# Second attention by pairs of heads with values stationary, and the convolution norm's variance by one-column products

### What does this kernel compute?

```python
def attend(q_nope, q_rope, k_nope, k_rope, v):
    s = (jnp.einsum('bqhd,bkhd->bhqk', q_nope, k_nope)
         + jnp.einsum('bqhr,bkr->bhqk', q_rope, k_rope)).astype(jnp.float32) * SOFTMAX_SCALE
    p = jax.nn.softmax(s, axis=-1).astype(v.dtype)
    return jnp.einsum('bhqk,bkhd->bqhd', p, v)

def conformer_conv(u, dw_w, dw_b, ln_g, ln_b):
    a, gte = jnp.split(u, 2, axis=-1)
    v = a * jax.nn.sigmoid(gte)
    v = dwconv(v, dw_w, dw_b)
    return jax.nn.silu(layer_norm(v, ln_g, ln_b))

def merge_groups(conv_out, attn_out, w_o, b_o):
    b, n = conv_out.shape[:2]
    cat = jnp.concatenate([conv_out, attn_out.reshape(b, n, N_HEADS * V_DIM)], axis=-1)
    return cat @ w_o + b_o
```

### Which lines change?

The exponentials of a pair of heads and two query tiles are gathered, turned, in `ET`. For each such group of four iterations, the values of one head (128 keys by 64) are the stationary side and 256 query columns move; the pair's two heads write the two halves of the partitions of one bank. The result comes out turned, features by queries, so it needs no turning later. The inverse sums are spread over rows (`rb2`), turned by TensorE, copied by ScalarE (`rt2`) and multiplied in by VectorE once for each pair of heads (128x512), followed by the split into high and low parts. The last group's products stand behind the channel sums. In the convolution norm the sums of squares are formed with the squares stationary and one column of ones moving; square root and reciprocal run on 128x4, and the result is spread, turned and read from PSUM. This work is placed between parts of wo2, whose weight units are reordered so that two feature tiles of the second half of the columns come before the convolution's tiles of the first half.

```diff
-        E2 = at("E2", V0 + 105 * KB, [P, 2, KEYS])
-        A2 = at("A2", V0 + 111 * KB, [P, 2, KEYS])
-        cl_t = at("cl_t", V0 + 105 * KB, [P, 6, SEQ])
+        E2 = at("E2", 24 * KB + 512, [P, 2, KEYS])
+        ET = at("ET", V0 + 93 * KB, [P, 2, 2, KEYS // P, SEQ // 2])
+        cl_t = at("cl_t", V0 + 93 * KB, [P, CC // P, SEQ])
+        OT = at("OT", 16 * KB, [P, HEADS // 2, SEQ])
+        rt2 = at("rt2", V0 + 8 * KB, [P, SEQ])
+        rb2 = at("rb2", V0 + 10 * KB, [P, NT, P])
...
-                            if tile_ready and k2 == 0:
+                            if tile_ready and k2 == first:
...
+                def pair_values(j, kts):
+                    p, half = j // 2, j % 2
+                    if kts[0] == 0:
+                        pe.wait_ge(a2_c, 4 * j + 4)
+                        if p and not half:
+                            pe.wait_ge(r2_copied, r2_copied_base + p)
+                            pe.wait_ge(a2_o, p - 1)
+                    for kt in kts:
+                        for s in range(2):
+                            hh = 2 * p + s
+                            m = pe.matmul(psum(6 + p % 2)[64 * s:64 * s + 64, half * 256:(half + 1) * 256], V2[:, kt, hh * VD:(hh + 1) * VD],
+                                          ET[:, j % 2, s, kt, :], start=(kt == 0), stop=(kt == 5))
+                    if kts[-1] == 5:
+                        m.then_inc(a2_pv, 1)
+                def rows_turned(bank):
+                    for t in range(NT):
+                        m = pe.transpose(psum(bank)[:, t * P:(t + 1) * P], rb2[:, t, :], ident[:, :])
+                    return m
+                def inverse_turned(p):
+                    pe.wait_ge(t_cat.scaled, t_cat.base + p + 1)
+                    if p:
+                        pe.wait_ge(a2_o, p)
+                    rows_turned(7 - p % 2).then_inc(t_cat.turned, 1)
                 for n in range(NI + 3):
                     if n < NI:
-                        hh, t = n // NT, n % NT
...
                         for kt in range(6):
                             m = pe.transpose(psum(4 + kt // 4)[:, (kt % 4) * P:(kt % 4 + 1) * P], E2[:, i % 2, kt * P:(kt + 1) * P], ident[:, :])
                         m.then_inc(a2_t, 1)
-                    if n >= 3:
-                        i = n - 3
-                        pe.wait_ge(a2_c, i + 1)
-                        if i >= 2:
-                            pe.wait_ge(a2_o, i - 1)
-                        for kt in range(6):
-                            m = pe.matmul(psum(6 + i % 2)[:, 0:VD], A2[:, i % 2, kt * P:(kt + 1) * P], V2[:, kt, (i // NT) * VD:(i // NT + 1) * VD],
-                                          start=(kt == 0), stop=(kt == 5))
-                        m.then_inc(a2_pv, 1)
-                pe.wait_ge(a2_o, NI)
+                    if 6 <= n < NI + 2:
+                        pair_values((n - 6) // 4, ((0, 1), (2,), (3, 4), (5,))[(n - 6) % 4])
+                    if n >= 11 and n % 8 == 3 and n < NI:
+                        inverse_turned(n // 8 - 1)
...
                 pe.wait_ge(cv_tap[0], 3 * CK)
                 pe.wait_ge(cv_tap[1], CK - 1)
+                pe.wait_ge(a2_c, NI)
                 for i in range(4):
-                    m = pe.matmul(psum(6), ones[:, :], Ca[:, i, :], start=(i == 0), stop=(i == 3))
+                    m = pe.matmul(psum(4), ones[:, :], Ca[:, i, :], start=(i == 0), stop=(i == 3))
                 m.then_inc(cl_sum, 1)
-                for k in range(4):
-                    if k >= 2:
-                        pe.wait_ge(t_cat.scaled, t_cat.base + k - 1)
-                    for t in range(NT):
-                        m = pe.transpose(psum(4 + k % 2)[:, t * P:(t + 1) * P], U[:, t, (4 + k) * P:(5 + k) * P], ident[:, :])
-                    m.then_inc(t_cat.turned, 1)
-                pe.wait_ge(cl_sq, 4)
-                for i in range(4):
-                    m = pe.matmul(psum(7), ones[:, :], cl_t[:, i, :], start=(i == 0), stop=(i == 3))
-                m.then_inc(cl_var, 1)
+                inverse_turned(3)
+                pair_values(7, range(6))
...
-                for c in range(2):
-                    token_chunk(UNITS["wo2"] + 4 * c, 4 * c, XH, XL, ready=cat_ready if c == 0 else None, last=4 if c else None)
-                chunk_by_tile(UNITS["wo2"] + 4, 4, 4, XH, XL)
+                def conv_rows(t):
+                    if t == 2:
+                        pe.wait_ge(cl_rs, 1)
+                        rows_turned(5).then_inc(cl_var, 1)
+                u = UNITS["wo2"]
+                token_chunk(u, 0, XH, XL, ready=cat_ready, last=2)
+                pe.wait_ge(cl_sq, 4)
+                for t in range(NT):
+                    for i in range(4):
+                        m = pe.matmul(psum(5)[:, t:t + 1], cl_t[:, i, t * P:(t + 1) * P], ones[:, 0:1], start=(i == 0), stop=(i == 3))
+                m.then_inc(cl_var, 1)
+                token_chunk(u, 0, XH, XL, ready=cat_ready, first=2, last=4, tile_ready=conv_rows)
+                token_chunk(u + 2, 4, XH, XL, last=2, tile_ready=lambda t: pe.wait_ge(cl_n, 4) if t == 1 else None)
+                token_chunk(u + 1, 0, XH, XL, ready=cat_ready, first=4)
+                token_chunk(u + 4, 4, XH, XL, first=2, last=4)
+                chunk_by_tile(u + 4, 4, 4, XH, XL)
...
+                def inverse_copied(p):
+                    a.wait_ge(t_cat.turned, t_cat.turned_base + p + 1)
+                    if p:
+                        a.wait_ge(a2_o, p)
+                    nc.scalar.copy(rt2[:, :], psum(7 - p % 2)).then_inc(r2_copied, 1)
                 for n in range(NI + 2):
                     if n >= 2:
                         i = n - 2
                         a.wait_ge(a2_t, i + 1)
-                        if i >= 2:
-                            a.wait_ge(a2_pv, i - 1)
-                        nc.scalar.copy(A2[:, i % 2, :], PS[:, 4:6, :].rearrange("p b n -> p (b n)")[:, 0:KEYS]).then_inc(a2_c, 1)
+                        if i % 4 == 0 and i >= 8:
+                            a.wait_ge(a2_pv, i // 4 - 1)
+                        nc.scalar.copy(ET[:, i // 4 % 2, i % 2, :, i // 2 % 2 * P:(i // 2 % 2 + 1) * P],
+                                       PS[:, 4:6, :].rearrange("p b n -> p (b n)")[:, 0:KEYS].rearrange("p (k q) -> p k q", q=P)).then_inc(a2_c, 1)
+                    if n >= 12 and n % 8 == 4 and n < NI:
+                        inverse_copied(n // 8 - 1)
...
+                inverse_copied(3)
+                a.wait_ge(cv_tap[1], CK - 1)
+                a.wait_ge(a2_pv, 7)
                 for i in range(4):
                     a.wait_ge(cl_dev, i + 1)
                     nc.scalar.activation(cl_t[:, i, :], Ca[:, i, :], ACT.Square).then_inc(cl_sq, 1)
-                    a.wait_ge(t_cat.turned, t_cat.turned_base + i + 1)
-                    if i == 0:
-                        a.wait_ge(cv_tap[1], CK - 1)
-                    nc.scalar.copy(tmp[:, (t_cat.base + i) % 4, :], psum(4 + i % 2)).then_inc(t_cat.scaled, 1)
                 a.wait_ge(cl_var, 1)
-                nc.scalar.activation(cl_t[:, 4, :], psum(7), ACT.Sqrt, scale=1.0 / CC, bias=eps_ln[:, :]).then_inc(cl_rt, 1)
-                a.wait_ge(t_cat.lo, t_cat.base + 4)
+                nc.scalar.activation(rstd[:, :], psum(5)[:, 0:NT], ACT.Sqrt, scale=1.0 / CC, bias=eps_ln[:, :]).then_inc(cl_rt, 1)
                 for i in range(4):
                     a.wait_ge(cl_n, i + 1)
                     if i >= 2:
...
+                def inverse_rows(p):
+                    v.wait_ge(a2_e, 8 * p + 8)
+                    step(v.reciprocal(es2[:, 3, 8 * p:8 * p + 8], es2[:, 2, 8 * p:8 * p + 8]))
+                    if p:
+                        v.wait_ge(t_cat.turned, t_cat.turned_base + p)
+                    v.tensor_copy(rb2[:, :, :].rearrange("p t (s e) -> p t s e", s=2), es2[:, 3, 8 * p:8 * p + 8].rearrange("p (t s) -> p t s", s=2).unsqueeze(3).to_broadcast([P, NT, 2, VD])).then_inc(t_cat.scaled, 1)
+                def pair_scaled(p):
+                    v.wait_ge(a2_pv, 2 * p + 2)
+                    v.wait_ge(r2_copied, r2_copied_base + p + 1)
+                    v.tensor_tensor(OT[:, p, :], psum(6 + p % 2), rt2[:, :], ALU.mult).then_inc(a2_o, 1)
+                def pair_high(p):
+                    v.wait_ge(a2_o, p + 1)
+                    v.tensor_copy(XH[:, p, :], OT[:, p, :]).then_inc(t_cat.hi, 1)
+                def pair_low(p):
+                    v.wait_ge(t_cat.hi, t_cat.hi_base + p + 1)
+                    v.tensor_tensor(XL[:, p, :], OT[:, p, :], XH[:, p, :].bitcast(F32), ALU.subtract).then_inc(t_cat.lo, 1)
...
-                    if n >= 4:
-                        i = n - 4
-                        v.wait_ge(a2_e, i + 1)
-                        step(v.reciprocal(es2[:, 3, i:i + 1], es2[:, 2, i:i + 1]))
-                        v.wait_ge(a2_pv, i + 1)
-                        hh = i // NT
```

(35 more changed lines are left out.)

### What does the profiler show before the change?

One profiled execution on the slowest core, in us unless ns is written; L12 is line 12 of the kernel. 1 busy time (PEld: TensorE's weight loads), 2 busy tenths in 40 slices (PEclk: granted clock), 3 DMA queues, 4 the chain that ended last, 5 costly groups with the idle time before them and its releaser, 6 DMA issues.

```text
span 1923.0 us, 25971 instructions
## 1 busy us (share of the span) xinstructions
PE 1820.7 (95%) x9518; PEld 1477.7 (77%) x9518; DVE 1295.9 (67%) x2443; ACT 785.3 (41%) x1276; POOL 39.2 (2%) x35
## 2 busy tenths in 40 slices
PE   7998999999999992999999999999999999999898
PEld 6785578888888862788888788789787778888786
DVE  4766866866886659536655787359887766676365
ACT  5226864432343363334421342345676353333111
POOL 0000000000000000000000000000132000000000
PEclk9999999999999996999999999999999999999999
DMA  6330002355555479333444666123101223223422
GB/s 205 100 99 23 1 16 97 127 153 162 161 156 156 144 251 146 132 101 129 153 143 146 211 226 211 66 97 101 43 13 45 66 77 100 96 94 102 163 90 75
DMA packets 99930, 225.02 MB, mean 117 GB/s; under 512 B 19296, under 2 KB 48608, under 8 KB 99824
## 3 DMA queue, kind: packets, MB, share of 16 engines
q1 hardware_dynamic: 53520, 166.81, 28.2%
q10 hardware_dynamic: 46304, 56.77, 9.6%
HBM read 202.68 MB, written 20.87 MB: 116 GB/s over the span
## 4 chain that ended last, share of the span: by engine, by line
PE 83%; DVE 11%; ACT 3%; issue 2%; DMA 1%; ACTq 1%; DVEq 0%; SPq 0%
PE PS L434 25%; PE PS L436 24%; PE PS L435 24%; PE PS L978 1%; DVE ST L2044 1%; DVE Sst L2051 1%; DVE Sst L2048 1%; PE PS L627 1%; DVE mx L1846 1%; PE PS L609 1%; DVE WL L1575 1%; PE PS L962 1%; DVE Ca L2139 1%; PE PS L542 1%; PE PS L970 1%
## 5 line engine op out<-in xcount | busy, mean ns | idle before, releaser
L1575 DVE TENSOR_TENSOR WL<-raw,WH 128x1024 fp32r<-128x1024 f32 x228 | 277.3, 1222 | 306.5 <-ACT WH L1062 295.3
L1062 ACT CAST WH<-raw 128x1024 fp32r<-128x1024 f32 x228 | 237.3, 1046 | 519.0 <-PE PS L436 449.6
L434 PE MATMUL PS<-XH,WH 128*128 128x512 f32 x928 | 365.9, 394 | 5.3 <-DVE XL L1609 5.1
L436 PE MATMUL PS<-XH,WL 128*128 128x512 f32 x928 | 362.3, 390 | 0.0
L435 PE MATMUL PS<-XL,WH 128*128 128x512 f32 x928 | 362.1, 390 | 0.0
L434 PE MATMUL PS<-WH,AH 128*128 128x512 f32 x688 | 270.5, 393 | 5.4 <-DVE AL L2342 5.4
L436 PE MATMUL PS<-WH,AL 128*128 128x512 f32 x688 | 268.6, 390 | 0.0
L435 PE MATMUL PS<-WL,AH 128*128 128x512 f32 x688 | 268.5, 390 | 0.0
L434 PE MATMUL PS<-WH,XH 128*128 128x512 f32 (+2 forms) x512 | 198.4, 388 | 16.1 <-DVE XL L1645 10.5
L434 PEld LDWEIGHTS PS<-XH,WH 128*128 128x128 f32 x928 | 174.9, 188 | 43.9 <-DVE XL L1609 6.0
L436 PEld LDWEIGHTS PS<-XH,WL 128*128 128x128 f32 x928 | 174.8, 188 | 36.6
(11 more groups left out here) (357 smaller groups left out, 2483.4 us busy)
## 6 DMA issues: line engine op xcount, KB each, us to landing
raw<-units_dram SPq DMA_DIRECT2D x272, 512.0 KB, 3.3
ada_late<-ada_units_dram ACTq DMA_DIRECT2D x48, 512.0 KB, 3.9
wi_scratch<-WIe ACTq DMA_DIRECT2D x16, 512.0 KB, 2.8
ca_scratch<-CAr ACTq DMA_DIRECT2D x32, 256.0 KB, 3.5
WI<-wi_scratch SPq DMA_DIRECT2D x16, 512.0 KB, 8.7
CA<-ca_scratch SPq DMA_DIRECT2D x16, 512.0 KB, 6.3
Tm<-k_scratch SPq DMA_DIRECT2D x8, 512.0 KB, 17.5
bc<-bc_dram ACTq DMA_DIRECT2D x16, 160.0 KB, 2.2
```

Source lines behind the costliest of these rows:

```text
L434: pe.matmul(o, lh, rh, start=start, stop=False)
L436: return pe.matmul(o, ll, rh, start=False, stop=stop)
L1062: nc.scalar.copy(WH[:, (u + n) % SLOTS], raw[:, s]).then_inc(hi_done, 1)
L1575: v.tensor_tensor(WL[:, s], raw[:, (u + n) % 2], WH[:, s].bitcast(F32), ALU.subtract).then_inc(unit_ready, 1)
```

### What were the times without the change?

| | before |
|---|---|
| time, median of 3 runs | 1922.88 us (1919.81 to 1924.55) |
| profiled execution: time | 1924.76 us |
| profiled execution: span | 1923.0 us |
| TensorE busy | 1820.7 us (95%) |
| VectorE busy | 1295.9 us (67%) |
| ScalarE busy | 785.3 us (41%) |
| last chain: TensorE / VectorE / ScalarE | 83% / 11% / 3% |
| granted TensorE clock, whole span | 0.98 |
| attention loop, first score product to first channel sum | 1369.64 to 1479.44 us |

### What happened to the run time?

The edit hardly moved the run time (-0.22%).

The changed kernel takes 1920.23 us (median of 17 runs, 1916.16 to 1924.17) against 1923.83 us for the kernel before (17 runs, 1919.81 to 1930.94) on the same chips. The ratio is 0.9978, 95% interval 0.9968 to 0.9988: 3.6 us less by the medians, 0.22%. The profiled execution of the changed kernel has a span of 1919.7 us, 3.3 us under that of before. Two executions of the whole case, one of 3958.06 us in experiment 3 and one of 2093.63 us of the kernel before, fell far out of their groups and count in no ratio.

The account below looks back on a forecast made before the run. TensorE was taken to bound the attention loop, with VectorE close behind. Savings of 7 us in the loop and 3.5 behind it, less 1.3 for the merge, gave about 9 us: 1914 us, between 1907 and 1921.

Parts of the forecast that it names:

- Opposite halves of the array overlap, and a record costs about 0.126 us: Attention loop's value products: two heads in opposite array halves, 6 records costing 0.76 us an iteration, 0.53 less.
- the 0.15 us an iteration that the prediction set aside: Attention loop: 0.15 us taken back from the value products' 0.53 us saving, for changes of shape.
- The loop saves 0.27 us in each of some 26 iterations, 7 us: Attention loop: 0.27 us saved in each of some 26 iterations, 7 us, with VectorE then needing nearly 3 us each.
- Behind the loop some 3.5 us are saved, with the narrow products at 3.5 us by their weight loads: Channel sums to second product with ones: about 3.5 us saved of 11.86; narrow products about 3.5 us at 0.11 each.
- The removal of the four turnings and their copies: Behind the loop: four turnings with copies, about 4.4 us, shrink to two small ones, 0.9 us.
- The later merge costs about 1.3 us: Output projection's end: merge of the first half begins one unit later, so VectorE may end about 1.3 us later.
- The norm's waits hide behind parts of the projection: Convolution norm behind the loop: its waits hide behind parts of wo2; no separate size given.

Follow-up runs that it names:

- experiment 3: The changed kernel with the one-column products ahead of the projection's first two feature tiles instead of behind them; 1919.74 us, ratio 0.9980 to the kernel before.

### Why was the prediction wrong in size?

The prediction was 1914 us, some 9 us of gain; the kernel gained 3.6 us (1920.23 against 1923.83 us). The sign was right, and the measured time lies near the upper end of the range of 1907 to 1921 us. The outcome is one within 0.3%, to which the prediction had given a chance of 0.20. The size was off by more than half. **Main cause: the attention part gained most of what was forecast for it, and the new convolution norm, with the projection's new order, gave more than half of that back.** With the attention part alone, and the norm and the projection as before, the kernel took 1916.18 us (ratio 0.9962, interval 0.9948 to 0.9975), and the stage behind the attention loop was 6.2 us shorter than with the whole change (54.27 against 60.45 us from the channel sums to the last merge). From the first score product to the last merge the attention part alone saved 9.5 us (156.0 against 165.5), the whole change 3.3. Of the 6.2 us between them, 3.6 come from TensorE's clock, which fell in the one-column products, and 1.65 from the later merge; 0.3 are the place of the products, and 0.6 are left between the mended norm and the old one. These shares are of the stage in the profiled executions; in the timed runs the whole change and the attention part alone are 4 us apart by the medians.

- **Opposite halves of the array overlap, and a record costs about 0.126 us: right.** In the loop twelve records of 256 columns took 1.01 + 0.58 us, 0.133 each, and the last group's 24 took 2.74 us, 0.114 each; a score product of as many columns (L997) takes 0.43 us for two records, 0.215 each. So two heads run nearly side by side. The Trainium skill, page "TensorEngine Tiling (Array Packing)", section "Key Properties", says that different tiles can load weights and multiply in parallel; the trace agrees, with a factor of 1.9. The same section says that a change of tiling mode drains TensorE. The trace fits, though no run tested it by itself: the 512-column score products behind the value products took 1.06 us in place of 0.91, and the 0.15 us an iteration that the prediction set aside was about right.

- **The loop saves 0.27 us in each of some 26 iterations, 7 us: mechanism right, size too high.** An iteration bound by TensorE fell from 3.29 to 2.95 us, 0.34 less. (The value products and the changes of shape alone gave 0.38 in the forecast; it took 0.27 because VectorE was thought to need nearly 3 us, and it was busy for 2.7.) By the row maxima, the lead over the kernel before grew to 7.3 us at the 23rd of 32 iterations (68.93 against 61.64 us after the first maximum) and then shrank to 5.4 us (101.04 against 95.60). In these last iterations VectorE binds, before and after: it converts weights, prepares the merge's rows and now also does the work on pairs. The last nine distances between row maxima sum to 34.0 us against 32.1 before. Three of VectorE's instructions there took longer in the changed kernel than the same ones elsewhere: a weight conversion 2.30 us in place of 1.21, a copy into `XH` 1.38 in place of 0.42, a spreading of the inverse sums into `rb2` 1.32 in place of 0.43, together 2.9 us. Each started while GpSimd was in the middle of an addition for the convolution (begun 0.49, 0.42 and 0.22 us earlier); those of the usual length in the loop started ahead of such an addition or behind it. That is more than the 1.9 us of lead lost, but it is only seen in the times; no experiment moved them apart. Counting the last group's products, which moved behind the sums, the loop saved 109.80 - (101.75 + 2.74) = 5.3 us, 1.7 less than forecast.

- **Behind the loop some 3.5 us are saved, with the narrow products at 3.5 us by their weight loads: this is the step that failed.** The removal of the four turnings and their copies was worth what was said, 4.0 us where 3.5 stood in the forecast (only one small turning is needed there while the wide product is kept): with the attention part alone, from the sums to the first projection product it took 10.6 us against 11.9, with 2.74 us of moved value products in it. But the narrow products were priced by weight loads at a clock taken for constant. Within them the granted clock fell from 1.00 to 0.50 (2.4 to 1.2 GHz); they took 4.22 us, and the next twelve products about 0.43 us each in place of 0.23. That put 0.7 us on the narrow products and 2.4 us on those behind them. With 64 columns moving in place of one, and nothing else changed, the clock stayed at 1.00, the 32 records took 3.52 us, as forecast, TensorE ended the projection 3.1 us sooner, and the stage was 3.6 us shorter. From the sums to TensorE's end of the projection the changed kernel so took 57.7 us against 55.4 before; less the moved 2.74 us that is a saving of only 0.5 us where 3.5 were forecast. The Trainium skill, page "TensorE: Matmul & The Clock Gate", Part 1, says that a gate lets all or half of the clock's pulses through by how busy the array has been; the two levels in the trace, 1.00 and 0.50, agree with that, and in three traces of three the clock fell while records with one moving column followed each other without a gap.

- **The later merge costs about 1.3 us: mechanism right, size too low.** The last merge started 2.8 us after TensorE's end of the projection in the changed kernel and 0.3 us after it in the kernel before, so it cost 2.5 us. With the clock mended the lag was 2.3 us, with the place of the norm too 1.9 us, and going back to the old order of the projection and the merge brought it to 0.3 and took 1.65 us off the stage (56.56 to 54.91 us). VectorE needs 18.0 us from the start of the merge to the last tile, and the new order leaves it 16.1 us before TensorE's end. The other 0.8 us of the lag went with the late norm: in the changed kernel's chain of waits conversions of weights and a weight transfer stand between it and the merge, which started 42.4 us after the sums, 38.9 with the clock mended and 38.6 with both.

- **The norm's waits hide behind parts of the projection: right for TensorE, wrong for VectorE.** TensorE hardly waited, but the norm's multiplications started 22.5 us after the sums in place of 16.0, and the chain over weight conversion and transfer passed the delay on to the merge. Placing the one-column products ahead of the projection made the norm 5.3 us earlier and the last merge 0.7 us, as the order of the projection then held the merge back; with the clock mended the same move was worth 0.3 us. The place of the products is thus no main cause.

- **The sum.** From the loop's start to the last merge the saving is 5.3 + 0.5 - 2.5 = 3.3 us where 7 + 3.5 - 1.3 had been forecast. The spans differ by as much (1923.0 and 1919.7 us), partly by chance, as the loop starts at another time in each execution. With 64 columns, the products ahead, and the old order, the kernel took 1917.21 us (ratio 0.9964, interval 0.9951 to 0.9976).

What stays open: the timed runs don't separate the kernel with 64 columns (ratio 0.9974, 0.9964 to 0.9984) from the changed one (0.9978, 0.9968 to 0.9988), though the stage is 3.6 us shorter in its trace: by the medians the gain is 0.7 us. Whether the clock fell in every timed execution of the changed kernel isn't recorded; it did in both of its profiles. The mean granted clock of each execution is on record: 0.9766 over the 17 of the changed kernel and 0.9775 over the 11 with 64 columns. By my estimate from the windows of the profile, where the fall is worth 3.4 us at full clock, 3.4 of 1920, the distance should be 0.0018. The stretch behind the stage was 0.3 to 1.6 us longer in the profiles of changed kernels than in that of before (387.9 us from the last merge to the end), which no experiment looked into. The clock falls there in every kernel. In the 40 us behind the last merge it averages 0.91 in the kernel before and with the attention part alone, and 0.87 in all six profiles with the new norm, with either order of the projection. Why, and what it costs, isn't shown.

### What carries over to other kernels?

Ahead of putting tiny products in the middle of dense matmul work, count on the clock: here 32 records with one moving column lost 0.7 us themselves and cost the products behind them 2.4 us, and moving 64 columns took less time than moving one. When work is cut into an output stage to fill waits, look at who ends last there: an order that suits TensorE can leave the engine that merges its results with too little time before the end. A 64-wide product on the stationary side is worth pairing with another one in the opposite half of the array: a record of 256 columns took 0.114 to 0.133 us here against 0.215 alone.

### What did the runs show that was not expected?

- 32 records with one column took 4.22 us behind the projection's first tiles and 5.16 ahead of them, as the clock fell within them; with 64 columns they took 3.52 and 3.79 us in the same places. The wide product with ones that they replace takes 3.70 us, so at full clock the narrow form gave TensorE at most 0.2 us.
- The clock returned to 1.00 only after some 5 us of dense products at half speed (1487.8 to 1492.9 us in the changed kernel). PE's busy share read 100% all the while. In the kernel before, TensorE was busy for only 0.67 and 1.06 of 2 us ahead of the second product with ones (1484 to 1488), and the clock stayed at 1.00.
- All changed kernels show a second stretch at half clock, in the part of the attention loop where VectorE binds: the granted clock of the window 1440 to 1460 is 0.91 in all seven traces with the changed attention, and 1.00 in the kernel before. In the changed kernel it is 0.50 from 1446 to 1448, and TensorE was busy for 0.81 of the 2 us from 1442 to 1444. The chain runs through VectorE there, and no cost of it was shown.
